# The importance product behind the second quarter of the value compression, and value rows turned between keys

### What does this kernel compute?

```python
kcb = compress(full[:, 0], pk, w1k, w2k)       # gelu(blocks @ w1) @ w2, 127 blocks of 2,048 numbers
vcb = compress(full[:, 1], pv, w1v, w2v)
...
p_c = masked_softmax(s_c, ...)                 # over the compressed blocks
imp = jnp.einsum('sghn,jn->sgj', p_c, cover)   # importance of each block of 64 keys
...
_, idx = lax.top_k(score, n_top)               # 16 blocks
k_g = ks[tok_c, g_idx]
...
p_s = masked_softmax(s_s, ...)                 # over the selected keys
o = g[..., 0:1] * o_c + g[..., 1:2] * o_s + g[..., 2:3] * o_w
```

### Which lines change?

In the list of turns, and in TensorE's program, the first two turns of the next sequence's value rows go between the third, fourth and fifth turns of keys, instead of behind the fifth. In the value compression `importance` moves from behind the first quarter to behind the second; `turn_output` stays behind the first.

```diff
@@ turn_uses
-        if 1 <= a <= NB_SEQ:
-            uses += [("s", a, i) for i in range(5)]
-        if step in SEQS_B:
-            uses += [("v", step, i) for i in range(4)]
+        keys = [("s", a, i) for i in range(5)] if 1 <= a <= NB_SEQ else []
+        value_rows = [("v", step, i) for i in range(4)] if step in SEQS_B else []
+        if keys and value_rows:
+            uses += keys[:3] + value_rows[:1] + keys[3:4] + value_rows[1:2] + keys[4:] + value_rows[2:]
+        else:
+            uses += keys + value_rows
@@ compress
-                    if i == 0 and kv == 1 and 1 <= q - 1:
-                        if 1 <= q - 2:
-                            turn_output(q - 2)
+                    if i == 0 and kv == 1 and 1 <= q - 2:
+                        turn_output(q - 2)
+                    if i == 1 and kv == 1 and 1 <= q - 1:
                         importance(q - 1)
@@ scores
                 turn_keys(q, 2)
+                if q + 1 in SEQS_B:
+                    turn_rows(q + 1, 1, 0)
                 turn_keys(q, 3)
+                if q + 1 in SEQS_B:
+                    turn_rows(q + 1, 1, 1)
                 pe.wait_ge(s["b_kc_kept"], q + 1)
                 wait(pe, "b_imp_read", q - 1)
                 wait(pe, "sc_kept", 6 * (q - 1))
                 turn_keys(q, 4)
-                if q + 1 in SEQS_B:
-                    turn_rows(q + 1, 1, 0)
-                    turn_rows(q + 1, 1, 1)
```

### What did one profiled run look like?

One profiled execution on the slowest core, in us unless ns is written; L12 is line 12 of the kernel. 1 busy time (PEld: TensorE's weight loads), 2 busy tenths in 40 slices (PEclk: granted clock), 3 DMA queues, 4 the chain that ended last, 5 costly groups with the idle time before them and its releaser, 6 DMA issues. The chain is left out here.

```text
span 2061.4 us, 33795 instructions
## 1 busy us (share of the span) xinstructions
PE 1872.5 (91%) x12653; PEld 1655.5 (80%) x12653; DVE 1065.3 (52%) x1856; ACT 743.5 (36%) x1497; POOL 707.6 (34%) x724
## 2 busy tenths in 40 slices
PE   6999989977999999769899989799999999999996
PEld 4777767856777777557778868699999999999995
DVE  5644543564354454567777843544444344443446
ACT  4311112212233443357677843432222332223322
POOL 0111111211232222354446732354444443445440
PEclk9999989988999999879999989899999999999998
DMA  6131102147789884660000032120112202121123
GB/s 183 30 110 42 42 17 100 62 119 120 111 112 120 104 104 52 103 118 12 11 11 22 2 103 89 38 81 27 57 42 62 61 25 60 42 62 58 26 92 124
DMA packets 157028, 141.98 MB, mean 69 GB/s; under 512 B 16633, under 2 KB 138186, under 8 KB 156546
## 3 DMA queue, kind: packets, MB, share of 16 engines
q1 hardware_dynamic: 152770, 131.43, 28.0%
q0 software_dynamic: 4096, 8.40, 3.0%
HBM read 124.27 MB, written 19.69 MB: 70 GB/s over the span
## 5 line engine op out<-in xcount | busy, mean ns | idle before, releaser
L2118 PE MATMUL banks<-halves 128*128 128x258 f32 (+2 forms) x5760 | 703.9, 285 | 16.2 <-DVE core L2367 9.8
L2118 PEld LDWEIGHTS banks<-halves 128*128 128x128 f32 x5760 | 698.3, 190 | 20.4 <-issue 13.9
L446 POOL TENSOR_TENSOR halves<-core,halves 128x512 fp32r<-128x512 f32 (+3 forms) x239 | 355.5, 1497 | 459.0 <-ACT halves L442 459.0
L437 PE MATMUL banks<-hidden 128*128 128x512 f32 (+1 forms) x1344 | 312.1, 389 | 10.1 <-DVE hidden L446 10.1
L442 ACT ACTIVATE halves<-core 128x512 fp32r<-128x512 f32 (+2 forms) x253 | 173.2, 700 | 385.3 <-PE banks L2118 333.7
L437 PEld LDWEIGHTS banks<-hidden 128*128 128x128 f32 x1344 | 243.2, 194 | 56.2 <-issue 11.0
L1166 PE MATMUL banks<-arena,blocks 128*128 128x254 f32 (+1 forms) x1152 | 253.1, 378 | 8.2 <-DMA blocks<-in_cmp_w_k 4.1
L1166 PEld LDWEIGHTS banks<-arena,blocks 128*128 128x128 f32 x1152 | 213.4, 198 | 38.9 <-issue 7.9
L1743 POOL TENSOR_SCALAR arena<-arena,kept 128x64 f32<-128x64 f32 (+8 forms) x192 | 123.2, 653 | 129.4 <-DVE arena L1795 127.6
L2379 DVE TENSOR_TENSOR core<-banks,core 128x516 f32<-128x516 f32 x144 | 99.1, 693 | 81.0 <-PE banks L2118 81.0
L1062 POOL DMA_DIRECT2D arena<-in_cache_kv x128 | 67.9, 530 | 206.6 <-PE banks L1210 180.5
(11 more groups left out here) (240 smaller groups left out, 2178.7 us busy)
## 6 DMA issues: line engine op xcount, KB each, us to landing
core<-in_cache_kv SPq DMA_DIRECT2D x128, 128.0 KB, 5.3
core<-in_w_gate SPq DMA_DIRECT2D x22, 512.0 KB, 4.1
core<-in_w_up SPq DMA_DIRECT2D x22, 512.0 KB, 5.3
core<-in_w_down SPq DMA_DIRECT2D x22, 512.0 KB, 4.5
core<-in_x_prompt SPq DMA_DIRECT2D x16, 512.0 KB, 3.3
arena<-in_cache_kv SPq DMA_DIRECT2D x128, 64.0 KB, 6.3
arena<-in_cache_kv POOLq DMA_DIRECT2D x128, 64.0 KB, 5.9
retention<-in_w_in SPq DMA_DIRECT2D x16, 448.0 KB, 6.2
```

The lines of the kernel that those rows point to most:

```text
L437: done = pe.matmul(out, left[a], right[b], start=(first and i == 0), stop=(last and i == 2))
L446: return engine.tensor_tensor(lo, x, hi.bitcast(F32), ALU.subtract)
L2118: done = pe.matmul(out, w[a], x[b], start=(first and n == 0), stop=(last and n == 2), skip_group_check=True)
```

### How fast was the old version?

| | |
|---|---|
| Median of 3 runs | 2057.57 us (2057.17 to 2060.01) |
| The profiled execution | 2063.09 us, span 2061.4 us, granted clock 0.962 |
| Stage of the sequences | up to about 900 us of the span |
| TensorE busy, 545 to 590 us | 42.52 of 45.00 us, clock 1.00 |
| TensorE busy, 728 to 774 us | 41.21 of 46.00 us, clock 0.96 |
| TensorE busy, 819 to 865 us | 34.59 of 46.00 us, clock 0.89 |
| Wait before `importance`, sequences 1 to 8 | 1.3, 1.2, 2.7, 2.7, 3.0, 3.0, 1.2, 3.4 us |

### What was expected?

TensorE was taken to set the pace between 545 and 865 us. 15.1 + 2.8 = 17.9 us, less about 1 us for collisions, gave 2057.6 - 17 = 2040.6 us, range 2035 to 2048 us.

### What happened to the run time?

Change in run time: -1.0%.

| | before | after |
|---|---|---|
| Median of 4 runs each | 2058.32 us | 2036.74 us (2035.11 to 2042.27) |
| Ratio of the times | | 0.9899, 95% interval 0.9878 to 0.9921 |
| The profiled execution | 2063.09 us, span 2061.4 | 2035.20 us, span 2033.4 |

What follows compares the result with a forecast made beforehand.

Steps and rivals of the forecast that it cites:

- The removed waits: TensorE's waits before the importance product: seven of eight products move, which removes 18.5 - 3.4 = 15.1 us.
- Slack of the later ranking: VectorE's ranking before the exponential: starts later, leaving about 9 us in a middle sequence and about 1 in the seventh.
- The interleaved turns: TensorE's waits in the key turns: ScalarE and VectorE emptying alternate banks saves 0.4 us per sequence, 2.8 us.
- The granted clock: Danger: a denser TensorE at 0.89 for all 320 us adds some 28 us, ending near 2068 us; slower: 0.04.
- Collisions: An allowance in the sum: about 1 us taken off the 17.9 us of gain.
- loads had over 10 us of slack: Copies of the pool and loads of pages were held to have over 10 us of slack.

### Why was the prediction right?

The forecast was 2040.6 us and the time 2036.74 us, from 2058.32. The main cause of the gain is the one that it named: TensorE no longer waits for VectorE's probabilities before the importance product. Moving the product alone gave 0.9902 of the time before, the whole change 0.9899. That the sum came so near is in part luck: one of its terms was nothing, and a larger one was left out.

- **The removed waits, 15.1 us.** Right. Seven waits of 1.21 to 2.98 us, 15.06 us in all, are gone, and the eighth is still 3.4 us.
- **Slack of the later ranking.** Right. A later product makes VectorE's ranking of the blocks later, and an exponential on ScalarE needs it. About 9 us between the two were expected in a middle sequence and about 1 in the seventh; the kernel after shows 8.4 and 1.5 us. With the product one quarter later still, the seventh sequence took 38.40 us in place of 35.99, with ScalarE waiting 2.24 us for the ranking, and the third to sixth stayed within 0.1 us: the slack is real, and short only at the seventh.
- **The interleaved turns, 2.8 us.** This step failed. It held that ScalarE emptying one bank while VectorE empties the other saves 0.4 us per sequence. With the turns interleaved and the product left in its place the ratio was 0.9998 (0.9982 to 1.0014), the seven intervals between sequences took 313.12 us in place of 312.93, and TensorE waited 1.54 us in place of 1.53 in the sequence read. The rows fill one bank between two keys, so all three keys fall into the other; VectorE had copied two keys in a row and now waits for each to be turned.
- **The granted clock.** It was weighed only as a danger. It turned out to be a gain of 4.95 us that the sum left out: three of the four waits of 2.7 to 3.0 us had let the clock fall, and each such sequence was 1.6 to 1.7 us longer than its wait explains (in one a quarter of the compression took 5.28 us in place of 3.59, at a granted clock of 0.72). With matmuls whose result nobody reads in those four waits, and the product in its old place, no quarter was slow, and the kernel took 2054.33 against 2059.04 us (ratio 0.9984, interval up to 1.0). The Trainium skill, in "TensorE: Matmul & The Clock Gate", section "HAM oscillation — how this bites in real kernels", describes the pattern: TensorE waits, its clock is throttled, and the next work starts slow. This case's trace agrees, with 5.28 us beside 3.59. In the page's example TensorE waits longer, and for loads; here 2.7 to 3.0 us of waiting for VectorE did it, three times out of four.
- **Collisions, 1 us.** Too small for the profiled execution, which lost 2.6 us: 1.9 in the first sequence to a new wait for rows that GpSimd copies as they land, 0.15 in the sixth, and 0.5 in the seventh, where the granted clock between its values and the next scores was 0.63 in place of 0.69. That loads had over 10 us of slack did not hold for the first sequence. But little of this belongs to the change. With the product alone moved neither the 1.9 nor the 0.5 us was there, and the seven intervals were 19.9 us shorter than before; with the filled waits, where nothing was moved, the seventh sequence lost the same 0.5 us. The wait for the copy in the first sequence goes with the time at which the sequences began: 1.9 us where the first scores came at 546.5 us, 0.9 at 548.7, 0.4 at 549.1, and none at 552.5 us or later.

By the profiles: 15.06 + 4.95 - 2.6 = 17.4 us, and the intervals from one sequence's scores to the next give 17.55. The two missed terms, 2.8 us too much and 4.95 us too little, partly cancelled. The remaining 4 us of the 21.6 are not traced to the change. In the six profiled executions the first score matmul came at 546.5 to 554.3 us, though almost the same program runs ahead of it, and the part from the last sequence's values to the end took 1168.3 to 1174.0 us. The interval of the ratio, 16.3 to 25.1 us, holds 17.55.

### What carries over to other kernels?

Where an in-order engine waits for a short side chain, put work that is independent of the chain in front of the wait, and check the slack of what follows at the last round, where the cover ends: here the middle sequences had 8.4 us and the seventh 1.5. Price a wait of TensorE with the work behind it, since here 2.7 to 3.0 us of waiting cost another 1.6 to 1.7 us in three of four cases. Before giving alternate turns of a two-bank ring to a second engine, see that the first engine's turns do not all end up in one bank.

### What did the runs show of the hardware?

A wait of one length did not always have one price. Of the two waits of 2.68 us one was followed by a quarter of 5.28 us and the other by 3.59 us; both waits of 2.97 and 2.98 us were followed by slow ones (5.02 and 4.81 us), none of the 1.2 to 1.3 us. The run with only the turns interleaved kept these waits and showed the same pattern: 5.28, 5.08 and 5.28 us behind the third, fifth and sixth products, and 3.59 us behind the fourth.

The longer waits themselves came of a collision. VectorE's scaling of 8 by 127 numbers takes 0.27 us alone, and took 1.74, 1.75, 2.04 and 2.03 us in the four middle sequences, where GpSimd copied rows at the same time. The kernel before, fourth sequence:

```profile
694.28 1.90 POOL L1082 COPY blocks<-core 128x2048 f32<-128x2048 f32 x1
...
694.52 1.75 DVE L1499 TENSOR_SCALAR core<-arena,core 8x127 f32<-8x127 f32 x1
```

The scaling ends at 696.27 us, the copy at 696.18 us. Where the copy came later, in the third sequence of the changed kernel, the scaling took 0.28 us. In the fifth and sixth sequences of the kernel before the record of the scaling starts 0.06 and 0.04 us ahead of the copy's and still ends 0.1 us behind it. The Trainium skill's "SBUF — State Buffer", section "Terms", says that the two engines share a pair of ports which one holds for a whole instruction while the other blocks; this trace agrees, since the short operation ends right behind the long one. The collision is still there after the change (1.73 us, above), but TensorE has a quarter to compute meanwhile.
